# First input unit in two contraction halves, with two granules of the modulation fetched before it and two behind

## The edit

In layer 0 the fetch order becomes ada0, ada2, in0, ada1, ada3, in1 and so on. The batch of four rows becomes two batches of two, adaP and adaQ, each with its own copy, columns, addition and gain. in0 is computed as k = 0 to 3 for all four output blocks, then (in layer 0) the second batch, then k = 4 to 7. The tiles of h are scaled one by one on VectorE and modulated on ScalarE alone. In layer 1 in0 has the same two halves with nothing between them.

```diff
 def granules(l):
-    first = [(l, f"ada{n}") for n in range(4)] if l == 0 else []
-    mixers = ["in0", "in1", "in2", ...
+    first = ["ada0", "ada2", "in0", "ada1", "ada3"] if l == 0 else ["in0"]
+    mixers = first + ["in1", "in2", ...
-BATCHES = {(0, "adaP"): [(0, f"ada{n}") for n in range(4)]}
+BATCHES = {(0, "adaP"): [(0, "ada0"), (0, "ada2")], (0, "adaQ"): [(0, "ada1"), (0, "ada3")]}
...
+                def half_in0(half):
+                    w = slot3((l, "in0"), KD)
+                    dst = bank(l, "in0")
+                    for j in range(4):
+                        for k in range(4 * half, 4 * half + 4):
+                            if j == 0:
+                                pe.wait_ge(ev("h1_act"), l * KD + k + 1)
+                            m = mm(dst[:, j * S:(j + 1) * S], w[:, k, j * P:(j + 1) * P], hT[:, k, :], start=k == 0 and j % 2 == 0, stop=k == KD - 1,
+                                   skip_group_check=True)
+                    return m
+
+                def two_granules(rows, cols):
+                    claim(l, rows)
+                    ada_rows(l, rows, BATCHES[l, rows], 0, 2)
+                    ada_columns(l, cols, rows, 2)
                 if l == 0:
                     pe.wait_ge(ev("cond_ready"), 1)
-                    claim(l, "adaP")
-                    ada_rows(l, "adaP", BATCHES[l, "adaP"], 0, 4)
-                    ada_columns(l, "colP", "adaP", 4)
-
+                    two_granules("adaP", "colP")
                 landed((l, "in0"))
-                w = slot3((l, "in0"), KD)
-                dst = claim(l, "in0")
-                for j in range(4):
-                    for k in range(KD):
...
-                        m = mm(dst[:, j * S:(j + 1) * S], w[:, k, j * P:(j + 1) * P], hT[:, k, :], start=k == 0, stop=k == KD - 1)
-                m.then_inc(full_of(l, "in0"), 1)
+                claim(l, "in0")
+                half_in0(0)
+                if l == 0:
+                    two_granules("adaQ", "colQ")
+                half_in0(1).then_inc(full_of(l, "in0"), 1)
...
                 for k in range(KD):
-                    if l == 0 and k % 2 == 0:
-                        continue
-                    if l:
-                        ac.wait_ge(ev("h1_scaled"), 1 + (l - 1) * KD + k + 1)
+                    if l == 0 and k % 4 == 0:
+                        row_of(l, ("adaP", "adaQ")[k // 4])
+                        ac.wait_ge(ev("gain1_ready"), k // 4 + 1)
+                    ac.wait_ge(ev("h1_scaled"), l * KD + k + 1)
                     act(hT[:, k, :], hT[:, k, :], ACT.Identity, bias=mods(l, 0, k, 1), scale=gain1[:, k:k + 1]).then_inc(ev("h1_act"), 1)
...
-                    V.tensor_tensor(hT[:], xT[:], var.unsqueeze(1).broadcast_to([P, KD, S]), ALU.mult).then_inc(ev("h1_scaled"), 1)
-                    add_ada(l, "colP", [(0, 0, 4, 0)])
-                    set_gain1(l)
-                    dv.wait_ge(ev("gain1_ready"), 1)
-                    dv.wait_ge(ev("h1_scaled"), 1)
-                    for k in range(0, KD, 2):
-                        V.tensor_scalar(hT[:, k, :], hT[:, k, :], gain1[:, k:k + 1], mods(l, 0, k, 1), ALU.mult, ALU.add).then_inc(ev("h1_dve"), 1)
-                else:
-                    for k in range(KD):
-                        V.tensor_tensor(hT[:, k, :], xT[:, k, :], var, ALU.mult).then_inc(ev("h1_scaled"), 1)
+                for k in range(KD):
+                    V.tensor_tensor(hT[:, k, :], xT[:, k, :], var, ALU.mult).then_inc(ev("h1_scaled"), 1)
+                if l == 0:
+                    for half in range(2):
+                        add_ada(l, ("colP", "colQ")[half], [(0, half, 1, 0), (0, 2 + half, 1, 1)])
+                        set_gain1(l, 4 * half, 4)
```

More of the change, by code:

```diff
@@ L81, in granules @@
 def granules(l):
-    first = [(l, f"ada{n}") for n in range(4)] if l == 0 else []
-    mixers = ["in0", "in1", "in2", "in4", "in5", "in6", "in7", "ada4", "ada5", "in3", "gA0", "ada6", "gA1", "wA", "ada7", "gB0", "gB1",
+    first = ["ada0", "ada2", "in0", "ada1", "ada3"] if l == 0 else ["in0"]
+    mixers = first + ["in1", "in2", "in4", "in5", "in6", "in7", "ada4", "ada5", "in3", "gA0", "ada6", "gA1", "wA", "ada7", "gB0", "gB1",
               "wB", "ada8", "ada9", "gC0", "gC1", "wC", "out0", "out1"]
-    return first + [(l, name) for name in mixers] + [(m, f"ada{n}") for m, n in ada_c(l)]
+    return [(l, name) for name in mixers] + [(m, f"ada{n}") for m, n in ada_c(l)]
 def fetch_order():
@@ L146, in layer_units @@
 def layer_units(l):
-    return ([("norm1", 3)] + ([("adaP", 4), ("colP", 3)] if l == 0 else [])
[1 row of a table removed]
+    return ([("norm1", 3)] + ([("adaP", 4), ("colP", 3), ("in0", 0), ("adaQ", 4), ("colQ", 3)] if l == 0 else [("in0", 0)])
[1 row of a table added]
                ("level3", 1), ("in6", 0), ("level4", 2), ("level5", 1), ("in7", 0), ("kdT", 2), ("U0", 1), ("U1", 2),
@@ L567, in _ @@
                     pe.wait_ge(ev("scatter_added"), last * 2 + 1)
+                def half_in0(half):
[12 more added lines that the diff above has]
+                    ada_columns(l, cols, rows, 2)
                 if l == 0:
                     pe.wait_ge(ev("cond_ready"), 1)
-                    claim(l, "adaP")
-                    ada_rows(l, "adaP", BATCHES[l, "adaP"], 0, 4)
-                    ada_columns(l, "colP", "adaP", 4)
+                    two_granules("adaP", "colP")
                 landed((l, "in0"))
-                w = slot3((l, "in0"), KD)
-                dst = claim(l, "in0")
-                for j in range(4):
-                    for k in range(KD):
-                        if j == 0:
-                            if l == 0 and k % 2 == 0:
-                                pe.wait_ge(ev("h1_dve"), k // 2 + 1)
-                            elif l == 0:
-                                pe.wait_ge(ev("h1_act"), k // 2 + 1)
-                            else:
-                                pe.wait_ge(ev("h1_act"), KD // 2 + (l - 1) * KD + k + 1)
-                        m = mm(dst[:, j * S:(j + 1) * S], w[:, k, j * P:(j + 1) * P], hT[:, k, :], start=k == 0, stop=k == KD - 1)
-                m.then_inc(full_of(l, "in0"), 1)
+                claim(l, "in0")
[3 more added lines that the diff above has]
+                half_in0(1).then_inc(full_of(l, "in0"), 1)
                 cols_unit(l, "in1", hT)
@@ L1145, in add_ada, with set_gain1 @@
                 taken(dv, l, name)
-            def set_gain1(l):
-                V.scalar_tensor_tensor(out=gain1[:], in0=mods(l, 1), scalar=1.0, in1=param("g1", KD * l, KD), op0=ALU.add, op1=ALU.mult).then_inc(ev("gain1_ready"), 1)
+            def set_gain1(l, lo=0, n=KD):
+                V.scalar_tensor_tensor(out=gain1[:, lo:lo + n], in0=mods(l, 1, lo, n), scalar=1.0, in1=param("g1", KD * l + lo, n), op0=ALU.add, op1=ALU.mult).then_inc(ev("gain1_ready"), 1)
             def weighed_sum(l, n):
```

## What the kernel has to compute

```python
cond = jax.nn.silu(c)
for l in range(DEPTH):
    mod = cond @ w_ada[l] + b_ada[l]
    shift1, scale1, gate1, shift2, scale2, gate2 = jnp.split(mod[:, None, :], 6, axis=-1)
    h = rms_norm(x, norm_attn_g[l]) * (1.0 + scale1) + shift1
    x = x + gate1 * mixer_block(h, positions, w_in[l], ...)     # begins with proj = h @ w_in
    h = rms_norm(x, norm_ffn_g[l]) * (1.0 + scale2) + shift2
    x = x + gate2 * moe_ffn(h, router_w, router_b, w_gate[l], w_up[l], w_down[l])
return rms_norm(x, final_norm_g)
```

## Baseline

| what | value |
|---|---|
| median of 3 runs | 1152.78 us (1151.55 to 1153.05) |
| profiled execution, its time | 1152.95 us |
| its span in the trace | 1151.1 us |
| PE busy | 1026.8 us, 89% |
| DVE, ACT busy | 462.6 us, 300.5 us |
| HBM read | 330.70 MB, 288 GB/s over the span |
| chain that ended last | PE 74%, DMA 18%, DVE 3%, ACT 3% |

### Profiler output for the unedited kernel

How to read it: one execution, slowest core, us unless ns; L and a number is a source line. 1 busy time by engine, 2 the same in 40 slices (tenths; PEclk the granted TensorE clock), 3 DMA queues, 4 the chain that set the end, 5 groups by cost and what they waited for, 6 DMA issues and landing times.

```text
span 1151.1 us, 14818 instructions
## 1 busy us (share of the span) xinstructions
PE 1026.8 (89%) x6056; PEld 690.8 (60%) x6056; DVE 462.6 (40%) x1070; ACT 300.5 (26%) x560; POOL 2.9 (0%) x10
## 2 busy tenths in 40 slices
PE   4999999999998999779979999999999879976766
PEld 2755658888884454435467556788888645433323
DVE  2134587447314233223331438855452234222223
ACT  2232231252303232212242212323330323211112
POOL 0000000000000000000000000000000000000000
PEclk9899999999999999988999999999999989999988
DMA  9962545655747999999994323657375469999992
GB/s 372 423 249 88 205 162 202 229 212 214 295 149 315 430 409 427 428 427 429 426 427 181 136 84 147 243 203 285 146 293 219 182 250 428 428 426 427 429 428 106
DMA packets 24251, 332.62 MB, mean 289 GB/s; under 512 B 2816, under 2 KB 3072, under 8 KB 4224
## 3 DMA queue, kind: packets, MB, share of 16 engines
q1 hardware_dynamic: 24192, 331.76, 70.4%
HBM read 330.70 MB, written 1.05 MB: 288 GB/s over the span
## 4 chain that ended last, share of the span: by engine, by line
PE 74%; DMA 18%; DVE 3%; ACT 3%; issue 1%; SPq 0%; DVEq 0%
PE pair L554 17%; PE pair L599 13%; DMA ring<-in_w_down 8%; DMA ring<-in_w_gu 8%; PE pair L850 8%; PE pair L689 7%; PE pair L819 5%; PE pair L867 4%; PE pair L876 3%; PE pair L586 3%; PE pair L793 2%; PE pair L762 2%; DMA ring<-in_w_ada 2%; PE pair L608 2%; PE pair L720 1%
## 5 line engine op out<-in xcount | busy, mean ns | idle before, releaser
L554 PE MATMUL pair<-hT,ring 128*128 128x256 f32 x896 | 196.0, 380 | 0.0
L554 PEld LDWEIGHTS pair<-hT,ring 128*128 128x128 f32 x896 | 169.7, 190 | 25.2 <-issue 2.4
L599 PE MATMUL pair<-ring,hT 128*128 128x512 f32 (+1 forms) x384 | 150.9, 549 | 3.1 <-DVE gate L1284 3.1
L599 PEld LDWEIGHTS pair<-ring,hT 128*128 128x128 f32 x384 | 70.4, 190 | 73.3 <-issue 73.2
L850 PE MATMUL pair<-ring,qT 128*32 128x512 f32 x768 | 92.9, 624 | 20.3 <-DMA ring<-in_w_gu 20.3
L819 PEld LDWEIGHTS pair<-gate,hT 128*128 128x128 f32 x640 | 78.8, 201 | 40.5 <-issue 33.7
L819 PE MATMUL pair<-gate,hT 128*128 128x128 f32 x640 | 86.1, 291 | 5.7 <-DVE gate L1480 5.7
L850 PEld LDWEIGHTS pair<-ring,qT 128*32 128x32 f32 x768 | 23.9, 113 | 82.0 <-issue 60.5
L867 PE MATMUL pair<-ring,kT 128*32 128x512 f32 x400 | 49.0, 619 | 23.3 <-DMA ring<-in_w_down 17.9
L876 PE MATMUL pair<-gate,bT 128*128 128x256 f32 x288 | 65.1, 379 | 0.0
L1161 DVE SCALAR_TENSOR_TENSOR kT<-ring,cond,kT 128x512 f32<-128x512 f32 x84 | 63.1, 752 | 3.0
(11 more groups left out here) (285 smaller groups left out, 1218.1 us busy)
## 6 DMA issues: line engine op xcount, KB each, us to landing
ring<-in_w_gu SPq DMA_DIRECT2D x43, 2048.0 KB, 27.5
ring<-in_w_ada SPq DMA_DIRECT2D x24, 2048.0 KB, 8.6
ring<-in_w_down SPq DMA_DIRECT2D x23, 2048.0 KB, 26.1
extra<-in_w_gu SPq DMA_DIRECT2D x21, 2048.0 KB, 21.5
ring<-in_w_in SPq DMA_DIRECT2D x14, 2048.0 KB, 29.2
ring<-in_w_gates SPq DMA_DIRECT2D x12, 2048.0 KB, 7.6
extra<-in_w_down SPq DMA_DIRECT2D x9, 2048.0 KB, 18.9
ring<-in_w_branch SPq DMA_DIRECT2D x6, 2048.0 KB, 7.4
```

The source lines that it names most:

```text
L554: m = mm(dst[:, j * S:(j + 1) * S], w[:, k, j * P:(j + 1) * P], rhs[:, k, :], start=k == 0, stop=k == KD - 1)
L599: m = mm(dst[:, 512 * t:512 * t + n], hT[:, k, t * P:t * P + P], w[:, k, :], start=k == 0, stop=k == KD - 1)
```

## On the chip

The kernel needs nearly the same time, 0.22% less.

| what | before | after |
|---|---|---|
| median of 20 runs each | 1151.41 us (1149.26 to 1156.38) | 1148.67 us (1147.12 to 1153.33) |
| ratio to before, 95% interval | | 0.9978 [0.9968, 0.9988] |
| profiled execution, its span | 1152.95, 1151.1 us | 1149.60, 1147.8 us |
| where in0 of layer 0 ends in that trace | 50.61 us | 49.83 us |

The account below looks back on a forecast made before the run. The prediction took the first 50 us as bound by the weight stream, then by TensorE. With one transfer moved, in0 would end near 45.5 against 50.61, 5.1 us less, giving 1147.9 us, range 1146.6 to 1150.8.

Parts of the forecast that it names:

- the sum: Head of layer 0: transfers, rows, copy, sums, gain and halves of in0 added up, in0 ending near 45.5 against 50.61, 5.1 us less.
- in0's first half would run from about 23.9 to 30.9: Layer 0: after ada2's rows and 2.79 us more, half of in0 takes 6.9 us in time that was idle.
- the scaling in eight pieces holds nothing up: Layer 0, before in0's first half: the scaling takes 2.77 us, from 19.5 to 22.3, before that half can start about 23.9.
- the rows, copy, sums, gain and second half after ada3 end near 45.5: Layer 0, after ada3 lands at 33.74: 1.92 of rows, 2.79 plus about 0.1, then 6.9 us for the other half.
- most of the low clock: Head of layer 0: most of the low clock goes as TensorE's gaps shrink, within the 5.1 us gain.
- a gain shrunk to 1.9 us, 1150.9: Head of layer 0, if low clock stays: last row costs 3.2, the half 1.93 more; gain about 1.9 us, 1150.9.
- what follows moves along: After in0 of layer 0: later work is released by TensorE and the weight stream moves too, keeping the 5.1 us.
- layer 1 is nearly neutral: Layer 1: it keeps its matmuls, and its new order is nearly neutral; no size given.
- the launch would take 1147.9 us: Whole launch: predicted time 1147.9 us, range 1146.6 to 1150.8.
- it gains over 0.2%: Whole launch: faster by over 0.2%, chance 0.87; within 0.2% 0.10, slower 0.03.

## Review

### Why the time fell, by less than the sum said

The main cause of the gain is the order of the transfers together with the split of in0, the first input unit of layer 0. The last granule of the modulation, ada3, lands one granule later (4.9 us), but half of in0 is done by then in time in which TensorE had waited for data. By the sum that is 6.9 us of matmuls less 4.9, a net of 2.0 us. Measured with the gaps of TensorE filled by matmuls of ones, so that the clock stayed high over the head of both kernels, in0 ends at 45.30 us against 47.38, 2.1 us earlier: from the last row matmuls of the modulation to the end of in0 it is 12.26 us (from 33.04) in the changed kernel and 19.00 (from 28.38) in the kernel before, 6.7 less, for a last row that begins 4.7 later. With the clock as it falls by itself in0 ended at 49.83 and 47.16 in two traces of the changed kernel and at 50.61 and 50.35 in two of the kernel before, 2.0 us between the means. Whole launches fell by 2.5 us (0.9978 [0.9968, 0.9988], and 0.9976 on another chip).

Point by point:

- That in0's first half would run from about 23.9 to 30.9, ahead of ada3's landing: right when the clock is high (23.61 to 30.80 in one trace). In the other it ran mostly at low clock, from 24.60 to 34.66, past ada3's landing (at about 34.3, an estimate: the row matmuls of the granule ada2 began at 19.60, and in the other trace those of ada3 began 14.7 us after them), and held up everything behind it. That the scaling in eight pieces holds nothing up was right: it ended at 23.09, ahead of the gain, at 23.83.
- That the rows, copy, sums, gain and second half after ada3 end near 45.5: right for full clock, 45.30 measured with fillers, but with two errors that cancel. ada3's row begins at 32.6 to 33.3 in the three traces that show it, not at 33.74, which gives back 0.4 to 1.1 us. The second half takes 7.35 us and not 6.9, and copy, sums, gain and first tile take 2.94 to 2.99 and not 2.89. For the longer half the likely reason, not shown by a run, is that its four tiles of h now come from ScalarE alone, in 2.08 us, while TensorE at 13.81 us for 64 instructions needs 1.7 for the eight on these tiles.
- That "most of the low clock" goes with the smaller gaps: wrong, and this is the step that failed. The sum had in0 end 5.1 us earlier. Of these, 1.9 us were structure (47.4 without a low clock in the kernel before, less 45.5) and 3.2 us were low clock, in the last row and in in0, counted as won. The changed kernel met low clock over both halves in one trace, 2.8 and 1.3 us above the 7.26 and 7.35 of full clock, and over the second half in the other, 1.6 us. It kept gaps of 0.81 us ahead of the sums and 1.15 to 1.25 ahead of each half, with only 1.0 us of small matmuls between them. Over all traces with such gaps a half met low clock in three places of six, and with matmuls of ones in the gaps in none of three; that the gaps bring the fall is likely from this, not shown. The prediction did name a gain shrunk to 1.9 us, 1150.9; the 2.5 us measured lie nearer to it than to the 4.9 forecast.
- That what follows moves along: right up to the experts. From the end of in0 to the first gather it is 316.3 to 316.4 us in six of eight traces, of both kernels and of altered forms; in the other two, with matmuls of ones in the gaps, it is 318.1, with the difference in one unit at a low clock (15.68 us for 13.99). From there on single traces part by 1 to 3 us by where the low clock falls (the first visit's 64 matmul instructions take 7.00 us in one trace and 8.21 to 9.70 in seven).
- That layer 1 is nearly neutral: right, in0 takes 15.74 us in either form, in both with a low clock (0.50 to 0.74) over its first 4 us.
- That the launch would take 1147.9 us: 1148.67 was measured, inside the range, and that is in part luck. The kernel before, with 20 runs, stands at 1151.41 and not at 1152.78, so 1.4 us of that distance are not the change's. The change itself is worth 2.5 us, about half of the 4.9 forecast (the 5.1 of the sum, taken off 1152.78, would even give 1147.7). That it gains over 0.2% is not settled either: 0.22%, with an interval from 0.12 to 0.32.

Two runs bound the reading. With the halves kept and in0 fetched last again the kernel took 1159.42 us (1.0075 [1.0053, 1.0098]): splitting without moving the transfer costs, and the gain does not come from the tiles of h on one engine or from layer 1, which that kernel keeps. The new order without the split was not run; an undivided in0 would have to wait for ada3 all the same, which lands 4.9 us later. With matmuls of ones in TensorE's gaps the changed kernel took 1146.69 us (0.9965 [0.9949, 0.9980]), its granted clock 1.00 over the head and in0 done at 45.30. That the low clock held back the head is shown by the lengths of the same matmuls at either clock; that the whole launch keeps what the head wins is not, since the interval takes in the changed kernel's own ratio, and the kernel before with such fillers had its in0 done 3.2 us earlier but its time at 0.9992 [0.9979, 1.0005]. Nor do head and launch agree in size: with fillers in both the launches are 3.8 us apart on one chip, the ends of in0 2.1.

The Trainium skill, page "TensorE: Matmul & The Clock Gate", section "Part 1: The HAM clock gate", says that low is the default and activity releases the clock, and that where it changes differs between runs of the same kernel. The traces agree on the second: 10.05 us in one and 7.26 in the other for the same 32 instructions. On the first they agree in part: with in0 fetched last again and TensorE idle for 10.94 us, the granted clock read 0.50 from 24 to 32 us, but in three traces the first 8 us, in which no matmul runs, read 1.00.

### What to carry to other kernels

When a unit waits for two streams of weights, fetch what lets half of it start, and count the gain as the work moved into idle time less the delay of what was pushed back; here 6.9 less 4.9. Do not count a low clock as won because its old gap is gone: give it a chance of its own wherever the new order still has gaps (here three places of six), and compare two orders with the clock held high in both. Judge a gain of a few microseconds by medians and by the place where the edited stretch ends, not by the difference of two spans.

### What the runs showed of the hardware that was not expected

- TensorE's clock fell to its lower level (1.2 of 2.4 GHz) twice in one trace with no idle place above 1.25 us ahead of the falls; two such places stood on either side of 1.0 us of small column sums. With the same places unfilled it did not fall in three cases of six. In the three traces with matmuls of ones ahead of and behind the last column sums the clock stayed at 1.00 in the first 60 us.
- The same untouched stretch, the first expert visit of layer 0, took 7.00, 8.36 and 9.70 us in three traces of two kernels, with a granted clock from 374 to 378 us of 1.00, 0.53 to 0.62, and 0.50 to 0.78; over eight traces 7.00 us came once, 8.21 to 9.70 seven times.
- A low clock avoided in the head of the kernel before (3.2 us in the trace) did not show in the median (1150.50 against 1150.97 us). In two of the three traces with matmuls of ones in the gaps a later unit, in3, took 15.68 us where it takes 13.98 to 13.99 in the other six.
